# Turning only one corner at level five, and spreading the output weights' high parts and output products over the last head's recurrence

**Profile.** How to read it: one execution, slowest core, us unless ns; L and a number is a source line. 1 busy time by engine, 2 the same in 40 slices (tenths; PEclk the granted TensorE clock), 3 DMA queues, 4 the chain that set the end, 5 groups by cost and what they waited for, 6 DMA issues and landing times. The chain is left out here.

```text
span 1285.7 us, 25720 instructions
## 1 busy us (share of the span) xinstructions
PE 1242.0 (97%) x10870; PEld 1072.7 (83%) x10870; DVE 898.5 (70%) x1077; ACT 722.0 (56%) x919; POOL 168.9 (13%) x140
## 2 busy tenths in 40 slices
PE   7999999999999999899979999999999999999987
PEld 6989899999988998678877888888888888888863
DVE  6655557445645556443368898988989898898868
ACT  7251336134514442442236788887787878888744
POOL 0020111021102110400011111111111101111000
PEclk9999999999999999899978999999999999999999
DMA  8101011111001101255318999999999999999988
GB/s 215 50 17 36 19 34 34 36 35 34 26 28 35 33 19 55 80 229 197 148 55 311 380 371 396 380 389 385 400 384 382 396 388 388 380 382 388 371 320 320
DMA packets 38217, 273.98 MB, mean 213 GB/s; under 512 B 8163, under 2 KB 8419, under 8 KB 25844
## 3 DMA queue, kind: packets, MB, share of 16 engines
q1 hardware_dynamic: 28484, 251.67, 52.0%
q0 software_dynamic: 9216, 16.80, 3.4%
q10 hardware_dynamic: 432, 4.27, 0.9%
HBM read 260.11 MB, written 29.36 MB: 225 GB/s over the span
## 5 line engine op out<-in xcount | busy, mean ns | idle before, releaser
L970 DVE TENSOR_TENSOR w_lo<-w_raw,w_hi 128x2048 fp32r<-128x2048 f32 x192 | 432.4, 2286 | 37.4 <-ACT w_hi L751 36.9
L751 ACT ACTIVATE w_hi<-w_raw 128x2048 fp32r<-128x2048 f32 x192 | 360.6, 1916 | 79.0 <-DMA w_raw<-in_w_up 54.3
L1319 PE MATMUL bank<-xn_hi,p_hi 128*128 128x364 f32 (+1 forms) x672 | 232.0, 345 | 4.6 <-DVE xn_lo L1847 2.5
L1321 PE MATMUL bank<-xn_hi,p_lo 128*128 128x364 f32 (+1 forms) x672 | 216.7, 322 | 0.0
L1320 PE MATMUL bank<-xn_lo,p_hi 128*128 128x364 f32 (+1 forms) x672 | 216.2, 322 | 0.0
L604 PE MATMUL bank<-w_hi,xgT_hi 128*128 128x512 f32 x512 | 206.3, 403 | 2.9 <-DVE xgT_lo L1028 2.9
L606 PE MATMUL bank<-w_hi,xgT_lo 128*128 128x512 f32 x512 | 201.5, 393 | 0.0
L605 PE MATMUL bank<-w_lo,xgT_hi 128*128 128x512 f32 x512 | 200.9, 392 | 0.0
L1319 PEld LDWEIGHTS bank<-xn_hi,p_hi 128*128 128x128 f32 x672 | 127.4, 190 | 7.6 <-DVE xn_lo L1847 2.8
L1320 PEld LDWEIGHTS bank<-xn_lo,p_hi 128*128 128x128 f32 x672 | 127.9, 190 | 0.3
L1321 PEld LDWEIGHTS bank<-xn_hi,p_lo 128*128 128x128 f32 x672 | 127.3, 189 | 0.0
(11 more groups left out here) (269 smaller groups left out, 1875.8 us busy)
## 6 DMA issues: line engine op xcount, KB each, us to landing
w_raw<-in_w_down SPq DMA_DIRECT2D x32, 2048.0 KB, 10.0
w_raw<-in_w_gate SPq DMA_DIRECT2D x31, 2048.0 KB, 10.8
w_raw<-in_w_up SPq DMA_DIRECT2D x31, 2048.0 KB, 9.9
p_raw<-in_w_tiles SPq DMA_DIRECT2D x28, 512.0 KB, 3.6
arena<-y_rows SPq DMA_DIRECT2D x8, 1024.0 KB, 13.7
arena<-in_tokens SPq DMA_DIRECT2D x10, 416.0 KB
w_out_raw<-in_w_out SPq DMA_DIRECT2D x4, 1024.0 KB, 9.6
arena<-in_tokens SPq DMA_DIRECT2D x8, 512.0 KB, 4.3
```

What stands on the lines that cost most here:

```text
L751: nc.scalar.activation(w_hi[m][:, half], wraw[m if raw is None else raw][:, half], ACT.Copy).then_inc(hi_done[m], 1)
L970: nc.vector.tensor_tensor(w_lo[m][:, half], wraw[m if raw is None else raw][:, half], w_hi[m][:, half].bitcast(F32), ALU.subtract).then_in ...
L1319: nc.tensor.matmul(out[:, 0:n], p_hi[slot][:, k, :], hi, start=(k == 0), stop=False)
L1321: m = nc.tensor.matmul(out[:, 0:n], p_lo[slot][:, k, :], hi, start=False, stop=(k == KD - 1))
```

**Starting point.**

| | before |
|---|---|
| median of three runs | 1290.89 us |
| profiled execution: time, span | 1287.59 us, 1285.7 us |
| mean granted TensorE clock | 0.985 |
| PE busy | 1242.0 us (97%) |
| DVE busy | 898.5 us (70%) |
| ACT busy | 722.0 us (56%) |
| POOL busy | 168.9 us (13%) |

**Task.**

```python
    lower = jnp.where(strict, jnp.einsum('bhnid,bhnjd->bhnij', kb, k) * decay, 0.0)
    sol = lax.linalg.triangular_solve(lower + eye, rhs, left_side=True, lower=True, unit_diagonal=True)
    ...
    def step(S, inp):
        qg_c, kd_c, u_c, w_c, intra_c, a_c = inp
        v_new = u_c - jnp.einsum('bhik,bhkv->bhiv', w_c, S)
        o_c = (jnp.einsum('bhik,bhkv->bhiv', qg_c, S)
               + jnp.einsum('bhij,bhjv->bhiv', intra_c, v_new))
        S = S * a_c[..., None, None] + jnp.einsum('bhik,bhiv->bhkv', kd_c, v_new)
        return S, o_c
    ...
    return jnp.concatenate([y_a, y_b], axis=-1) @ w_out
```

**Patch.** It does four things. The level-five turn (`ttr5`) no longer transposes whole 104x104 matrices: it turns only the 32x32 corner that level five has filled, into bank 1 instead of banks 3 to 5, and ScalarE copies only that corner; it stands behind `z6` instead of ahead of it, followed by the sums of the mixer norm (`sum_pieces`). The last gate projection (GB, piece 2) is cut in two halves, the second behind `ttr4`. In the last head ScalarE makes one high part of the output weights ahead of the corner copy and one in each of the steps 0 to 6 (before: two ahead of the mixer norm, two behind it, one in each of steps 0 to 3), and the low parts are dealt anew between VectorE and GpSimd. The eighteen output units of the steps are dealt as 0, 1, 1, 1, 1, 1, 3, 3, 3, 4 instead of 0 and then 2 in each step, and VectorE's product of the mixer output moves from step 4 to step 2.

```diff
-        HI_ORDER, LO_POOL, LO_DVE = [0, 1, 2, 4, 5, 6, 3, 7], [0, 2, 5, 3], [1, 4, 6, 7]
+        HI_ORDER, LO_POOL, LO_DVE = [0, 1, 2, 4, 5, 6, 3, 7], [0, 2, 3, 7], [1, 4, 5, 6]
...
-            ROUNDS += [f"z{n}", f"rz{n}"] + ([f"ttr{n}"] if n < LEVELS - 1 else [])
+            ROUNDS += [f"z{n}"] + ([f"ttr{n - 1}"] if n == LEVELS - 1 else []) + [f"rz{n}"]
+            ROUNDS += [f"ttr{n}"] if n < LEVELS - 2 else []
...
+                    if name == LAST_TURN:
+                        pe.wait_ge(proj_dve, by_dve(h, GB, 2))
+                    if name == "r" + LAST_Z:
+                        pe.wait_ge(gdn_dve, at(DVE_R, h, LAST_Z, g))
...
-                        elif name in FULL_TURNS:
-                            m = nc.tensor.transpose(o, rT[0:C, c, :], ident[0:C, 0:C])
+                        elif name == LAST_TURN:
+                            b, q = CORNERS[0]
+                            m = nc.tensor.matmul(bank[1][q, 32 * c:32 * c + 32], rT[0:C, c, q], ident[0:C, b], start=True,
+                                                 stop=True)
...
-                for i in range(2 * third, 2 * third + 2):
-                    early_unit(2 * c + i // 3, range(i % 3, i % 3 + 1))
+            EARLY_AT = [(0, 0), (0, 1), (1, 1), (2, 1), (3, 1), (4, 1), (5, 3), (8, 3), (11, 3), (14, 4)]
...
+                first, n = EARLY_AT[c]
+                for i in range(n * third, n * third + n):
+                    early_unit(first + i // 3, range(i % 3, i % 3 + 1))
...
-                         "ttr3": [(GB, 1, LOW)], "z4": [(GB, 1, HIGH)], "rz4": [(GB, 2)]}
+                         "ttr3": [(GB, 1, LOW)], "z4": [(GB, 1, HIGH)], "rz4": [(GB, 2, LOW)], "ttr4": [(GB, 2, HIGH)]}
...
+                        if name == LAST_Z:
+                            rnd(h, LAST_TURN)
+                            pe.wait_ge(sq_done, h + 1)
+                            pe.wait_ge(proj_dve, by_dve(h, GB))
+                            sum_pieces(pe, h, "mix", sq[0], bones)
...
-                    if n == 5:
-                        pe.wait_ge(sq_done, h + 1)
-                        pe.wait_ge(proj_dve, by_dve(h, GB))
-                        sum_pieces(pe, h, "mix", sq[0], bones)
...
+            def corner_turned(h):
+                b, q = CORNERS[0]
+                act.wait_ge(gdn_done, at(ROUNDS, h, LAST_TURN, 2))
+                nc.scalar.activation(tI[q, :, b], bank[1][q, 0:32 * NC].rearrange("p (a b) -> p a b", a=NC),
+                                     ACT.Copy).then_inc(gdn_act, 3)
...
-                    grp(h, f"ttr{n}", tI)
+                    if last and n == 5:
+                        w_out_high(0)
+                    if n < LEVELS - 2:
+                        grp(h, f"ttr{n}", tI)
+                    else:
+                        corner_turned(h)
...
-                    if last and n == 5:
-                        w_out_high(0)
-                        w_out_high(1)
...
-                if last:
-                    w_out_high(2)
-                    w_out_high(3)
...
-                    if last and c < 4:
-                        w_out_high(c + 4)
+                    if last and c < 7:
+                        w_out_high(c + 1)
...
-                if last:
-                    w_out_low(1)
...
-                    if last and c in (1, 2, 5):
-                        w_out_low({1: 4, 2: 6, 5: 7}[c])
+                    if last and c in (1, 3, 4, 5):
+                        w_out_low({1: 1, 3: 4, 4: 5, 5: 6}[c])
...
-                    if c == (4 if last else 1):
+                    if c == (2 if last else 1):
...
-                    w_out_low(2)
...
-                    if last and c in (1, 4):
-                        w_out_low(5 if c == 1 else 3)
+                    if last and c in (2, 6, 8):
+                        w_out_low({2: 2, 6: 3, 8: 7}[c])
```

More of the change, by code:

```diff
@@ L1236, in layer_kernel @@
         CORNERS = [(BLOCKS[0], BLOCKS[1]), (BLOCKS[2], BLOCKS[3])]
-        FULL_TURNS = ("ttr0", f"ttr{LEVELS - 2}")
+        LAST_TURN = f"ttr{LEVELS - 2}"
         ACT_R = [r for r in ROUNDS if r in ("ktr", "grow") or r.startswith("ttr")]
@@ L1417, in rnd @@
                         pe.wait_ge(gdn_act, at(ACT_R, h, prev, g))
-                    if prev in DVE_R:
+                    if prev in DVE_R and name != LAST_TURN:
                         pe.wait_ge(gdn_dve, at(DVE_R, h, prev, g))
@@ L1478, in early_unit, with early_third @@
                 out_product(t, b, [k], parts)
-            def early_pair(c, third):
-                for i in range(2 * third, 2 * third + 2):
-                    early_unit(2 * c + i // 3, range(i % 3, i % 3 + 1))
+            EARLY_AT = [(0, 0), (0, 1), (1, 1), (2, 1), (3, 1), (4, 1), (5, 3), (8, 3), (11, 3), (14, 4)]
+            def early_third(c, third):
+                first, n = EARLY_AT[c]
+                for i in range(n * third, n * third + n):
+                    early_unit(first + i // 3, range(i % 3, i % 3 + 1))
             STEP_TILES = ([{1: range(2, 5), 2: range(5, 8)}] + [{0: range(0, 3), 1: range(3, 5), 2: range(5, 8)}] * (NC - 2)
@@ L1495, in step_fill @@
                 def step_fill(c, third):
-                    if last and c:
-                        early_pair(c - 1, third)
+                    if last:
+                        early_third(c, third)
                     if not last and third in STEP_TILES[c]:
@@ L1549, in mixer @@
                             fill(h, *part)
-                    if n < LEVELS - 1:
+                        if name == LAST_Z:
[4 more added lines that the diff above has]
+                    if n < LEVELS - 2:
                         rnd(h, f"ttr{n}")
```

**After the run.** Run time went up by 0.75%.

The changed kernel took 1298.36 us (median of 15 runs, 1293.6 to 1305.56) and the kernel before 1289.06 us (median of 15 runs, 1284.11 to 1295.06). The ratio is 1.0075, with a 95% interval of 1.0057 to 1.0093: slower by about 9 us, where a gain of 2 us was forecast.

The account below looks back on a forecast made before the run. In the last head TensorE was taken to wait for ScalarE between the level-five turn and the recurrence's second step. Terms -2 - 1 + 0.5 + 0.6 gave about -2 us: 1288.8 us, range 1283.5 to 1294.0.

Parts of the forecast that it names:

- Heads 0 to 2: Full turn becomes a corner of roughly 0.3 us, but later gate projection and ScalarE's order cost 0 to 0.4 us each.
- ScalarE's order: In heads 0 to 2, with the later gate projection, it gives back the turn's gain: 0 to 0.4 us lost each.
- The corner turn: In heads 0 to 2 the full turn, 1.32 us in the last head, becomes roughly 0.3 us off the chain.
- VectorE late by about 0.9 us: Moving half the last gate projection behind the level-four turn delays VectorE's copy of the level-five product by about 0.9 us.
- The last head: 3.9 us leaves ScalarE's chain before the recurrence's second step; partly offset by delays, 1.5 to 2.5 us gained.
- The long wait for ScalarE: In the last head TensorE idles 2.40 us until ScalarE copies the first step's result.
- The recurrence: Last head: one unit less in first half-clock steps saves some 1 us; three or four units in last steps cost about 0.5.
- the thinner steps: In the recurrence at full clock VectorE's chain sets the step, so thinner steps save little.
- The rival that was named: One unit per step leaves TensorE too idle; three or four more half-clock steps, nearly 1 us each, plus other heads' losses: 1293.5 us.

**Why the prediction was wrong.**

**The main cause.** TensorE's clock is at half for longer, in the profile in heads 0 to 2, because the change takes work off TensorE at level five. Ten full 104x104 transposes (1.32 us) became twenty small matmuls, and between the last projection and the norm sums TensorE now has nothing but 32- and 40-column tiles. Over the runs, the time at half clock rose from 46.6 to 61.9 us; in the profile it is 6.8 us in each of heads 0 to 2, in which the norm sums take 3.83 us instead of 1.93. This is the largest single cause, and about half of the 9 us. In head 1, 6.8 us at half clock cost 2.1 us; in ten runs of one kernel, 33 us cost 9.0. At 0.3 us for each us at half clock, the 15.3 us more are an estimated 4 to 5 us. The rest is two delays in each of heads 0 to 2, of 0.6 and 0.8 us, which are worked out below.

Three experiments show that it is the work and not the waiting. With the last gate projection whole again, and so without the new 1.40 us wait, the clock fell all the same (58.0 us at half clock, ratio 1.0044). With the split of that projection alone and the full turn kept, the wait came but the clock held (44.7 us, ratio 1.0039). With ten full transposes added again whose result nothing reads, no stretch was left in heads 0 to 2 (45.9 us), but the ratio was still 1.0056, since the clock is only part of the loss. It is the average over runs that shows this: every kernel with the full turn or with added work had 44.7 to 48.4 us at half clock, every one without 55.3 to 69.7. A single execution does not. The changed kernel with VectorE's low part (what the high part leaves of the projection weights) put behind its copy of z6 kept its full clock in heads 0 to 2 in the profiled execution, and the kernel before with the split had a fall of 3.4 us in head 1. What a low clock costs is seen best in the former, one and the same kernel: its four runs with a mean clock of 0.984 or more averaged 1289.0 us, its four at 0.975 or less 1298.0 us.

The Trainium skill ("TensorE: Matmul & The Clock Gate", section "What's actually happening") says that "the default state is throttled, and activity releases the throttle". By that rule work that nothing reads should keep the clock up, and the runs agree: two added matmuls took the time at half clock from 61.9 to 48.4 us. The same page of the Trainium skill (section "HAM oscillation — how this bites in real kernels") tells of a clock lost while TensorE waits for DMA; here it was lost with no wait over 0.25 us in the 10 us before, in a run of small matmuls, and the measurement decides.

**Heads 0 to 2, which were put at 0 to 0.4 us lost each.** They lost 3.6, 3.5 and 2.3 us. Head 1 went from 122.51 to 125.97 us, 3.46 lost, and its terms can be read from one profiled execution each. With VectorE's low part moved out of the way and the clock at full in that head it took 123.27 us, which is 0.8 over the kernel before: this is ScalarE's order. The norm's logarithms began 6.68 us after z5 before and 7.48 us after it in that run, because the sums and the corner copy now stand behind z6, and TensorE waited 0.57 us for them ahead of the first step, where it had not waited before. The forecast had this term, in the 0 to 0.4 us. With the low part in its place and the clock at full (work added in the wait) the head took 123.89 us, 0.6 more: this is VectorE being late. With the clock at half it took 125.97, another 2.1. This term the forecast did not have for heads 0 to 2: it took no loss of clock into account there. It is the step that failed.

**The corner turn was put at 0.3 us.** At full clock it took 0.82 us, against 1.32 us for the full turn, or 1.10 us for ten full transposes that wait for nothing; a tenth of the elements is not a tenth of the time.

**VectorE late by about 0.9 us, since half of the last gate projection comes later.** The mechanism was right, and for heads 0 to 2 it was mis-sized: it was to fit, with ScalarE's order, into the 0 to 0.4 us. TensorE waited 1.40 us ahead of rz5 in head 1 and 1.14 us in the last head. With nothing but the split, the kernel before took 1294.26 us, ratio 1.0039, some 5 us more; in the changed kernel, where the full turn is off the path, the same delay is the 0.6 us of head 1. It is the second cause.

**The last head, put at 1.5 to 2.5 us gained up to the start of the recurrence.** It gained 1.2 us: from z4 to the first step's output matmul 21.36 us before (500.15 to 521.51), 20.19 after (511.83 to 532.02). The long wait for ScalarE (2.40 us) shrank to 0.47 as forecast, but ScalarE stood 4.59 us until the output weights had landed, which held back its corner copy by 0.7 us, and the norm sums ran partly at half clock (3.03 us).

**The recurrence, put at 1 us gained and 0.5 lost.** From the first step's output matmul to the norm sums of the output it went from 32.12 to 31.89 us, 0.2 gained, and both terms were mis-sized. The first two steps took 5.74 us instead of 8.05, 2.3 gained, but mostly by luck: they ran at full clock, while the kernel before was at half until 527.8 us. At half clock a step with one unit took 3.97 and 4.03 us (changed kernel with work added in the wait) against 4.68 us with two, 0.7 each. The steps with three and four units cost 2.1 us, not 0.5. That VectorE's chain sets the thinner steps was right: at full clock a step with one unit takes 2.90 us, as one with two did; with three units it is 3.19 us and with four 3.66 us. So the dealing of the last head is no gain at the same clock. From z4 to the norm sums of the output, the changed kernel with work added in the wait took 54.62 us and the kernel before 53.48 us, each with 10.2 us at half clock there.

**The rival that was named had the clock, but mainly in the wrong place.** It had TensorE too idle to get its clock back in the last head's thin steps, for 1293.5 us. In the changed kernel's profile the clock was at 1.00 there from 533 us on, also with one unit a step; with ten transposes added at level five, though, the first four steps did run at half clock, at 3.97 to 4.49 us instead of 2.84 to 3.79. In the changed kernel it fell in the heads that were taken to be neutral, and the time came out beyond even that.

**What to carry to other kernels.**

Matmuls that look like waste may be what holds TensorE's clock. Before thinning a stretch of small matmuls, look at the granted clock there in several runs, and count what a fall costs (here 2.1 us for 6.8 us at half clock) once per pass of the loop. When a piece of work is moved later, follow the engine that consumes it: here one half of a projection moved back by one round kept VectorE on its low part when a copy on the path was due. When VectorE's low part was put one copy later, the wait only moved, from 1.40 us ahead of rz5 to 1.94 us ahead of z6, and the kernel took 1304.1 us; put where VectorE waits anyway, behind its copy of z6, it left 0.27 us and 1291.54 us.

**What the runs showed of the hardware that was not expected.**

With the projection whole again and the corner turn kept, the granted clock fell in head 2 during a run of small matmuls, with no TensorE wait over 0.25 us in the 10 us before and TensorE busy for 9.38 of them. In head 1 of the kernel before TensorE was also busy for 9.38 us of the 10 that end at the same point, 2.9 us after z5 began, and there the clock held. So the busy time of the profile does not tell whether the clock holds. Whether it falls differs from run to run of one kernel: the same instructions gave mean clocks from 0.970 to 0.986, and times 9 us apart. How little work is too little was not measured, and why the clock can fall 2.8 us after z5 began, before the missing transposes would have done much, stays open.
